# A hybrid decoder step on one core: the second half of h evicted ahead of a sum, tiles of squares folded, and three pieces of the work between mixer and FFN in a new order

**Trace summary.** How to read it: one execution, slowest core, us unless ns; L and a number is a source line. 1 busy time by engine, 2 the same in 40 slices (tenths; PEclk the granted TensorE clock), 3 DMA queues, 4 the chain that set the end, 5 groups by cost and what they waited for, 6 DMA issues and landing times.

```text
span 2168.8 us, 37749 instructions
## 1 busy us (share of the span) xinstructions
PE 2025.3 (93%) x15937; PEld 1946.6 (90%) x15937; DVE 1088.6 (50%) x1115; ACT 734.9 (34%) x619; POOL 76.1 (4%) x182
## 2 busy tenths in 40 slices
PE   7999986899999999999999898898998988988987
PEld 5999985699999999999999898898998988988986
DVE  4333325444434444437734575556556555555655
ACT  4333332343334443343343332232322322322322
POOL 0000002000000000000000110000000000000000
PEclk9999997899999999999998899999999999999997
DMA  6545522567676676747663344545645645655532
GB/s 232 169 158 173 181 72 73 179 208 259 217 223 219 229 230 222 251 149 277 235 215 117 117 156 138 173 165 180 225 165 177 219 164 181 215 175 197 188 126 59
DMA packets 187432, 396.15 MB, mean 183 GB/s; under 512 B 10745, under 2 KB 19985, under 8 KB 185786
## 3 DMA queue, kind: packets, MB, share of 16 engines
q1 hardware_dynamic: 182236, 359.38, 50.1%
q10 hardware_dynamic: 4567, 32.23, 3.7%
q0 software_dynamic: 528, 3.08, 0.4%
HBM read 374.87 MB, written 47.09 MB: 195 GB/s over the span
## 4 chain that ended last, share of the span: by engine, by line
PE 89%; DVE 5%; ACT 3%; issue 2%; DMA 0%; ACTq 0%; DVEq 0%; SPq 0%
PE ps L1666 26%; PE ps L1668 26%; PE ps L1667 26%; PE ps L1639 3%; ACT w_hi L726 1%; DVE w_lo L1095 1%; PE ps L1922 1%; PE ps L1652 1%; PE ps L1879 1%; PE ps L1885 1%; DVE H L1505 1%; PE ps L1645 1%; PE ps L1817 0%; PE ps L1910 0%; DMA x_nat<-in_x_prompt 0%
## 5 line engine op out<-in xcount | busy, mean ns | idle before, releaser
L1666 PE MATMUL ps<-xn_hi,w_hi 128*128 128x288 f32 x3104 | 925.5, 298 | 18.4 <-DVE w_lo L1095 6.2
L1668 PE MATMUL ps<-xn_hi,w_lo 128*128 128x288 f32 x3104 | 920.2, 296 | 0.0
L1667 PE MATMUL ps<-xn_lo,w_hi 128*128 128x288 f32 x3104 | 918.9, 296 | 0.0
L726 ACT ACTIVATE w_hi<-w_raw 128x2048 fp32r<-128x2048 f32 (+1 forms) x272 | 514.1, 1890 | 1111.9 <-PE ps L1668 1099.0
L1095 DVE TENSOR_TENSOR w_lo<-w_raw,w_hi 128x2048 fp32r<-128x2048 f32 (+1 forms) x272 | 614.4, 2259 | 548.3 <-ACT w_hi L726 548.2
L1666 PEld LDWEIGHTS ps<-xn_hi,w_hi 128*128 128x128 f32 x3104 | 587.4, 189 | 28.7 <-issue 11.3
L1667 PEld LDWEIGHTS ps<-xn_lo,w_hi 128*128 128x128 f32 x3104 | 587.2, 189 | 0.0
L1668 PEld LDWEIGHTS ps<-xn_hi,w_lo 128*128 128x128 f32 x3104 | 587.2, 189 | 0.0
L1666 PE MATMUL ps<-act_hi,w_hi 128*128 128x288 f32 x704 | 219.3, 312 | 60.2 <-DVE H L1507 57.4
L1667 PE MATMUL ps<-act_lo,w_hi 128*128 128x288 f32 x704 | 217.3, 309 | 0.0
L1668 PE MATMUL ps<-act_hi,w_lo 128*128 128x288 f32 x704 | 217.3, 309 | 0.0
(11 more groups left out here) (284 smaller groups left out, 1506.9 us busy)
## 6 DMA issues: line engine op xcount, KB each, us to landing
w_raw<-in_w_in SPq DMA_DIRECT2D x104, 1024.0 KB, 6.6
w_raw<-in_w_up SPq DMA_DIRECT2D x88, 1024.0 KB, 5.1
w_raw<-in_w_down SPq DMA_DIRECT2D x44, 1024.0 KB, 5.1
k_half<-in_cache_k SPq DMA_DIRECT2D x64, 256.0 KB, 3.4
v_half<-in_cache_v SPq DMA_DIRECT2D x64, 256.0 KB, 3.3
w_raw<-in_w_o SPq DMA_DIRECT2D x16, 1024.0 KB, 5.2
out<-in_cache_win ACTq DMA_DIRECT2D x32, 512.0 KB, 4.4
w<-in_cache_win SPq DMA_DIRECT2D x40, 256.0 KB, 4.2
```

The costliest lines, as they stand in the source:

```text
L726: e.activation(w_hi[s][:, 0:k, 0:n], w_raw[slot][:, 0:k, 0:n], ACT.Copy).then_inc(hi_ready, 1)
L1666: e.matmul(dst, w_hi[s][:, r, cols], x_hi[:, k0 + r, :], start=first and r == 0, stop=False)
L1667: e.matmul(dst, w_hi[s][:, r, cols], x_lo[:, k0 + r, :], start=False, stop=False)
L1668: mm = e.matmul(dst, w_lo[s][:, r, cols], x_hi[:, k0 + r, :], start=False, stop=last and r == k - 1)
```

**Starting point.**

- runs: 2168.53 / 2170.81 / 2171.68 us
- the profiled execution: 2170.57 us, of it the span that the trace shows: 2168.8 us
- PE busy: 2025.3 us, 93% of the span
- DVE, ACT, POOL busy: 1088.6, 734.9 and 76.1 us
- mean granted clock of PE: 0.957 of full speed
- HBM: 374.87 MB read, 47.09 MB written, 195 GB/s over the span

**Reference program.**

```
x = x + rmsnorm(einsum('ntd,de->nte', merged, w['w_o']), w['norm_mix_post'])
hn = rmsnorm(x, w['norm_ffn_pre'])
h = einsum('ntd,df->ntf', hn, w_up)                  # 2048 -> 2 x 5632 channels
hc = conv_b + sum(conv_w[i] * he[:, i:i + T] for i in range(3))   # 3 taps along the tokens
gate, val = split(hc, 2)
y = einsum('ntf,fd->ntd', gelu(gate) * val, w_down)
x = x + rmsnorm(y, w['norm_ffn_post'])
```

**Patch.** It has these parts.

1. In the FFN rounds with a down projection, `h_out(i, 1, ...)` stands directly behind the `lo` of unit 9, ahead of `y_add(i, 0, ...)` and of the `lo` of unit 10.
2. In `mix_post` and `ffn_post`, and in `ffn_pre`, a tile of squares is folded in half by DVE (chunks 0 and 1 plus chunks 2 and 3), and `col_sums` runs over 2 chunks, 6 matmuls a tile.
3. The `lo` of FFN unit 1 moves ahead of `mix_post`'s variance, from behind `low_chunks(1, 4)`.
4. The squares of x for `ffn_pre` move on ACT from before round 0's unit 4 to behind the `hi` of it, and the adds of them on DVE to behind the `lo` of unit 4. On PE the sums over the partitions stand behind unit 5 of round 0, no longer behind unit 4, and the spreading of 1/rms behind unit 6, no longer behind unit 5.

```diff
@@ ACT: squares of x, round 0
         high_chunks(12, 16)
-        for q in range(4):
-            x1_squares(q)
...
                 hi(ffn_unit(i, j))
+                if j == 4 and not down:
+                    for q in range(4):
+                        x1_squares(q)
@@ DVE
+        def fold(tag, sq, what, ready):
+            for s, v in ready:
+                e.wait_ge(s, v)
+            e.tensor_tensor(sq[:, 0:2, :], sq[:, 0:2, :], sq[:, 2:4, :], ALU.add).then_inc(dve.sem, dve.step((tag, "fold", what)))
+
+        def fold_sum(tag, sq, q):
+            fold(tag, sq, q, [(dve.sem, dve.at((tag, "sum", q)))])
...
                 add_squares("mix_post", sq_b[:, 1], sq_b[:, 2], 2, (2,))
-        e.wait_ge(act.sem, act.at(("mix_post", "sq", 3)))
+                fold_sum("mix_post", sq_b[:, 2], 2)
+        fold("mix_post", sq_b[:, 3], 3, [(act.sem, act.at(("mix_post", "sq", 3)))])
         for c in range(4):
...
+        lo(ffn_unit(0, 1))
         col_variance("mix_post", 3, 0)
...
         low_chunks(1, 4)
-        lo(ffn_unit(0, 1))
...
         low_chunks(12, 16)
-        add_squares("ffn_pre", sq_x[0][:, :, :], sq_x[1][:, :, :], 1, (0, 1))
-        for q in (2, 3):
-            e.wait_ge(dve.sem, dve.at(("ffn_pre", "sum", q - 1)))
-            add_squares("ffn_pre", sq_x[0][:, :, :], sq_x[1][:, :, :], q, (q,))
...
                 lo(ffn_unit(i, j))
+                if j == 4 and not down:
+                    add_squares("ffn_pre", sq_x[0][:, :, :], sq_x[1][:, :, :], 1, (0, 1))
+                    for q in (2, 3):
+                        e.wait_ge(dve.sem, dve.at(("ffn_pre", "sum", q - 1)))
+                        add_squares("ffn_pre", sq_x[0][:, :, :], sq_x[1][:, :, :], q, (q,))
+                    fold_sum("ffn_pre", sq_x[1], 3)
...
                 lo(ffn_unit(i, 9))
+            h_out(i, 1, u0 + 8)
+            if down:
                 y_add(i, 0, ffn_unit(i, 8))
                 lo(ffn_unit(i, 10))
-            h_out(i, 1, u0 + 8)
             conv_pair(i, 1, 0)
...
         add_squares("ffn_post", sq_f[:, 1], sq_f[:, 2], 2, (2,))
+        fold_sum("ffn_post", sq_f[:, 2], 2)
+        fold("ffn_post", sq_f[:, 3], 3, [(act.sem, act.at(("ffn_post", "sq", 3)))])
@@ PE
         def col_sums(tag, bank, at, sq, first):
-            for c in range(4):
+            for c in range(2):
...
-                    if fixed and i == 0 and s == 1 and j == 0:
-                        e.wait_ge(dve.sem, dve.at(("ffn_pre", "sum", 3)))
+                    if fixed and i == 0 and s == 1 and j == 1:
+                        e.wait_ge(dve.sem, dve.at(("ffn_pre", "fold", 3)))
                         col_sums("ffn_pre", 2, 288, sq_x[1], True).then_inc(pe.sem, pe.step(("ffn_pre", "ss")))
-                    if fixed and i == 0 and s == 1 and j == 1:
+                    if fixed and i == 0 and s == 1 and j == 2:
                         e.wait_ge(dve.sem, dve.at(("ffn_pre", "diag")))
```

More of the change, by code:

```diff
@@ L2063, in _ @@
         mm.then_inc(pe.sem, pe.step("histc"))
-        e.wait_ge(dve.sem, dve.at(("mix_post", "sum", 2)))
+        e.wait_ge(dve.sem, dve.at(("mix_post", "fold", 2)))
         col_sums("mix_post", 3, 0, sq_b[:, 2], True)
-        e.wait_ge(act.sem, act.at(("mix_post", "sq", 3)))
+        e.wait_ge(dve.sem, dve.at(("mix_post", "fold", 3)))
         col_sums("mix_post", 3, 0, sq_b[:, 3], False).then_inc(pe.sem, pe.step(("mix_post", "ss")))
@@ L2117, in _ @@
         e.wait_ge(y_added, 4 + 4 * 10 + 4)
-        e.wait_ge(dve.sem, dve.at(("ffn_post", "sum", 2)))
+        e.wait_ge(dve.sem, dve.at(("ffn_post", "fold", 2)))
         col_sums("ffn_post", 7, 0, sq_f[:, 2], True)
-        e.wait_ge(act.sem, act.at(("ffn_post", "sq", 3)))
+        e.wait_ge(dve.sem, dve.at(("ffn_post", "fold", 3)))
         col_sums("ffn_post", 7, 0, sq_f[:, 3], False).then_inc(pe.sem, pe.step(("ffn_post", "ss")))
```

**Predicted.** PE bounds the kernel (89% of what ended last). Savings of 80.8 (eviction), 8.4 (w_o to round 1) and 3.5 (folds) sum to 92.7: 2170.6 becomes 2078 us; likeliest 2070 to 2085 (0.80), range 2068 to 2098.

**Effect.** Run time went down by 4.3%.

The changed kernel took 2078.08 us (median of four runs, 2073.13 to 2079.32), against 2170.98 us before. The ratio is 0.957, 95% interval 0.9552 to 0.9587. 2078 was forecast. The profiled execution is the shortest of the four, 2073.13 us, of it 2070.9 in the span.

What follows compares the result with a forecast made beforehand.

Steps and rivals of the forecast that it cites:

- Part 1: FFN rounds 1 to 10: evicting h ahead of the sum of y removes stall and low clock, 10 x 8.08 = 80.8 us.
- The 2.5 us of low clock: Behind the stall at 2080.76: 5.66 us at 1.2 GHz, whose 23 matmuls cost 2.5 us more than at full distance.
- The margin of the eviction: In each FFN round, the moved eviction releases PE 0.46 us before its first matmul of unit 9 needs it.
- Folds in ffn_post: At the end, 12 instead of 24 one-column matmuls save 4.22 us, the first fold costs 0.75: -3.5 us.
- From w_o to round 1: Parts 3 and 4, followed as a chain of times: round 1's unit 3 ends at 1275.4 instead of 1283.78, 8.4 us earlier.
- The wait for unit 4: Round 0: PE's 4.06 us wait for unit 4's low part goes, since the squares move behind its high part.
- The new wait before round 1's unit 0: 1/rms reaches DVE one unit later, so PE stands 2.9 us for the low part; 1.5 us of low clock added.
- The wait for unit 5: Round 0: the moved squares and adds delay unit 5's low part to 1224.6, and PE loses 0.2 us.
- A small stall that stays: FFN rounds keep 1 to 4 us of stall each, 10 to 50 us missing, about 2105 us; chance 0.13.
- transfers that bind: Weights come no faster than 185 GB/s, so the time stays, about 2159 us; chance 0.04 shared with a non-early eviction.
- an eviction bound to something else: h's eviction waits for something other than unit 7, such as POOL's tail copies; about 2159 us, chance 0.04 shared with transfers.
- a clock that needs the break: Without breaks, long matmul runs drop to 1.2 GHz; 5.2 us more a unit, 2284 us at 40 units; chance 0.02.

Runs made afterwards that it cites:

- h_late2: Changed kernel with three extra DVE adds, outputs unused, ahead of the eviction of h's second half in the ten rounds: 2089.29 us in a single run.
- after_again: The changed kernel once more, unaltered, beside a later group of runs: 2075.99 us, ratio to the kernel before 0.9586.
- lo_back: Changed kernel with part 3 alone undone, the low part of FFN unit 1 again behind low_chunks(1, 4): 2071.75 us, ratio to the kernel before 0.9553.
- h_mid: Changed kernel with the second half of h evicted between the sum of y and the low part of unit 10: 2113.56 us.
- end_flat: Changed kernel without the two folds of ffn_post, column sums there again on four chunks a tile: 2075.89 us.

**Why the prediction was right.**

**Part 1** (forecast -80.8 us, ends 66 and 80.8): -81.17 by stages, and alone on the chip 81 us both ways. The reckoning of a round, twelve units at the distance seen between two stalls, was exact: 76.32 us. The step that carried it was to take the price of a stall from the distance between rounds, which holds the low clock as well: 8.08 instead of 5.74 us a round. The 2.5 us of low clock that the prediction read off beside it are those of the last stall alone. In the ten stalls the slow stretch lasts from 2.8 to 6.2 us and the rounds from 83.6 to 85.1; 8.08 is their mean. A forecast from the list of waits alone would have said 57. The margin of the eviction is 0.35 us, not 0.46, and was enough. That nothing else came late in the round also held. In the loop stalls of 1.63 us were harmless to the clock ten times in ten, and those of 2.85 us harmful five times in ten. The Trainium skill (TensorE: Matmul & The Clock Gate, "Why this matters for your kernels") says that a long enough idle gap between bursts of matmuls brings the low clock back. The series of the loop agrees: 0 of 10 behind 1.63 us, 10 of 10 behind 5.74.

**Folds in ffn_post** (forecast -3.5, ends -2.7 and -4.2): -2.5 us in the profiled pair, just outside the smaller end, and about 3 over all traces but one. The number of matmuls and the price of a fold (0.76, forecast 0.7) were right. What was mis-sized is the time of the short matmuls: the prediction called the 176 ns of a record a price at the low clock and halved 8.45 us, but the 8.45 are a mixture. Here is the clock under them (columns as in the earlier trace rows), before:

```profile
2135.50:2136.40 0.90, 0.90 (x9) 0.90 (x9) 0.00 (x0) 0.90 (x1) 0.00 (x0) 1.00 0.00 0
2137.40:2144.00 6.60, 6.52 (x32) 6.43 (x32) 0.04 (x1) 0.65 (x1) 0.00 (x0) 0.51 0.75 118
```

and after:

```profile
2040.30:2041.30 1.00, 0.96 (x5) 0.99 (x5) 0.56 (x1) 0.98 (x3) 0.00 (x0) 0.50 0.00 0
```

Before, the first 20 or so of 48 records ran at 2.4 GHz, 0.11 us apart, and the others at 1.2 GHz, 0.21 apart; after, the clock was at 1.2 GHz from the first, so 24 records cost 5.25 and not the 4.2 that the prediction named as a sign. In `h_late2`, wholly at 1.00, they took 2.81. The Trainium skill's figure (TensorE: Matmul & The Clock Gate, "LDWEIGHTS (loading the stationary operand)"), 107 ns for a weight load, gave an estimate of 1.8 us for this part. The trace has that distance at the full clock, 0.11 us, but twice as much at the low one. The runs show about 3, nearer to the row's 3.5.

**From w_o to round 1** (forecast -8.4, ends -4 and -9.9): -10.15 in the profiled pair, just outside the larger end, and -7.35 with `after_again`. Step by step: mix_post gained 2.4 (forecast 2.2; the prediction then went on with 2.4 without a reason); without part 3, as in `lo_back`, it would have been 4.1. The wait for unit 4 went. The new wait before round 1's unit 0 is 3.13 us (forecast 2.9). The wait for unit 5 was forecast as 0.2 us and is 1.42: DVE's low part came as early as reckoned (47.3 us behind w_o, forecast 48.4), but unit 4 was done 2.2 us before its forecast time, since unit 3 ran wholly at the full clock in that execution (before, the six us behind its wait had 0.72). In `after_again`, where it did not, PE never stood for unit 5. The 1.5 us of low clock taken for the new wait did not come in the profiled execution and did come in `after_again`, behind a wait of the same length:

```profile
1242.30:1248.30 6.00, 5.95 (x34) 5.98 (x35) 5.96 (x9) 1.44 (x2) 0.82 (x3) 0.73 0.85 299
```

For after itself the same six us show 45 matmuls and a clock of 1.00:

```profile
1243.30:1249.30 6.00, 5.99 (x45) 6.00 (x46) 5.96 (x10) 1.42 (x2) 0.81 (x3) 1.00 0.83 276
```

So the 1.5 us, set as a middle between nothing and 2.5, are either due or not. Over the seven traces with the changed order the stage gained 7.3 to 10.2 us, 9.0 on average; that the forecast of 8.4 lies among them owes something to the fact that the clock fell in some of them.

**The rivals.** A small stall that stays, transfers that bind (204 GB/s moved without a wait), an eviction bound to something else, and a clock that needs the break: none came. That the sum came out within 0.1 us of the median is luck. The medians of this one kernel beside two groups of runs were 2078.08 and 2075.99 us, and four executions of it spread over 6.2 us.

**What to carry to other kernels.**

Price a stall of a busy TensorE by the distance between repeats of the loop, not by the wait that the list shows: the clock that it costs can add two fifths and more. In this loop it did so behind stalls of 2.85 and 5.74 us and never behind 1.63, but that is no safe bound, as the next section shows. When a repeated stall hangs on one item of an in-order engine, look for what that item really needs; here it needed the unit before, and stood behind two items that needed the current one. Where a change gives and takes in one stage, as the moved squares and the later 1/rms did, ask for the taking part alone to be undone: that was worth 5.6 us more.

**What the runs showed of the hardware that was not expected.**

A stall of one and the same length can keep or lose the clock. In `h_mid` it alternates strictly: 2.85 us, lost in rounds 1, 3, 5, 7 and 9. Eight traces have the wait of 3.13 us before round 1; four kept the clock behind it and four lost it. The wait of 2.81 us before the last down projection lost it in thirteen of fourteen. Shorter waits can lose it as well: behind the one of 1.9 us before round 0's unit 3, with another of 1.5 us before unit 2, the clock fell in six of fourteen, the kernel before among them. What decides which was not tried.

A PE that shows as busy does not always have the full clock. Column sums fill these 8.3 us of `end_flat`, and the clock stayed at 0.50:

```profile
2045.30:2053.60 8.30, 8.30 (x40) 8.23 (x39) 0.00 (x0) 1.47 (x3) 0.00 (x0) 0.50 0.56 98
```

The stretch from the start to the last w_o unit, all but identical in these kernels, varied between 1167.1 and 1175.3 us; its cause was not looked into.
